# Attention outputs transposed by TensorE, five row buffers for the first norm, and two projections moved into the prologue

## What was changed

The 32 DMA transposes of `YG` go. TensorE transposes four 128 x 128 tiles into a fill bank (a new pass kind, `yt`, four a group), and ScalarE copies them into `REG`; the last quarter of group 7 is done inside the merge. The first sequence's norm reads its rows from five buffers (three `XIN`, two `TST`) in place of three. The lambda vectors are loaded late, and their arithmetic stands at the end of the prologue. The q and k projections of group 1 move from group 0's units into the prologue's end, between the row maxima, for both sequences. The weights of group 1 wait for eight normed rows of the first sequence.

```diff
-PASS_PARTS = {"q": 4, "k": 4, "v": 8, "ks": 1, "gi": 1, "gm": 1, "gr": 1, "mt": 1}
+PASS_PARTS = {"q": 4, "k": 4, "v": 8, "ks": 1, "gi": 1, "gm": 1, "gr": 1, "mt": 1, "yt": 1}
...
+        lag = 3.3 if g < 4 else 6.3
+        plan += [(36 + (b + 1) * (2 * b + 3) + lag, ("yt", g, b, 0, 0)) for b in range(3)]
+        if g >= 1:
+            plan += [((3.3 if g <= 4 else 6.3), ("yt", g - 1, 3, 0, 0))]
     if s < 8:
         qk = [st for c in range(4) for kind in "qk" for st in proj(kind, s, c)]
-        plan += spread(qk, 0.5, 35.5)
+        if s >= 2:
+            plan += spread(qk, 0.5, 35.5)
...
-    tail += rest[:6] + [("gm", 0, 1, 2, 0)] + rest[6:9] + [("gm", 0, 1, 3, 0)] + rest[9:]
-    return out + [("fill", st) for st in tail]
+    tail += [st for c in range(2) for st in proj("qk"[c], 1, 0)]
+    nxt = [st for c in range(1, 4) for kind in "qk" for st in proj(kind, 1, c)]
+    for i, st in enumerate(rest):
+        tail.append(st)
+        if i in (5, 8):
+            tail.append(("gm", 0, 1, 2 + (i > 5), 0))
+        tail += nxt[24 * i // 28:24 * (i + 1) // 28]
+    return out + [("fill", st) for st in tail] + [("lam", 0)]
...
+    XFIRST = XIN + TST
...
+        if what == "n" and seq == 0:
+            e.wait_ge(s_xf[k % 5], 16 * (k // 5 + 1))
+            return XFIRST[k % 5]
...
     def program_pe(e):
         e.wait_ge(s_const, 32)
-        e.wait_ge(s_cset, 6)
...
+        def y_transposes(seq, g, b, bank):
+            psb = ps[:, bank, :].bitcast(BF16)
+            if g < 4:
+                e.wait_ge(s_fin, 128 * seq + 16 * g + 8 + 2 * b + 2)
+            else:
+                e.wait_ge(s_dy, 32 * seq + 8 * (g - 4) + 2 * b + 2)
+            for t in range(4):
+                ins = e.transpose(out=psb[:, t * 128:(t + 1) * 128], in_=YG[g % 2][:, 4 * b + t, :], identity=ident[:])
+            return ins
...
                     if step == 1:
-                        e.wait_ge(s_yt, 256 * (seq + 1))
                         e.wait_ge(s_fin, 128 * (seq + 1))
+                        y_transposes(seq, 7, 3, MBANK[1][0]).then_inc(s_yt, 1)
+                    if step == 2:
+                        e.wait_ge(s_ytc, seq + 1)
...
     def program_act(e):
-        e.wait_ge(s_cset, 6)
-        e.activation(out=lams[:, 2:4], in_=lams[:, 0:2], func=AF.Exp).then_inc(s_clam, 1)
+        e.wait_ge(s_cset, 3)
...
+        def y_copy(seq, g, b, bank):
+            return e.activation(out=REG[1 - seq % 2][:, g, b * 512:(b + 1) * 512],
+                                in_=ps[:, bank, :].bitcast(BF16)[:, 0:512], func=AF.Copy)
...
+                elif kind == "lam" and seq == 0:
+                    e.wait_ge(s_lam, 2)
+                    e.activation(out=lams[:, 2:4], in_=lams[:, 0:2], func=AF.Exp).then_inc(s_clam, 1)
...
+                if g == 1 and seq == 0:
+                    e.wait_ge(s_hn, 8)
...
-        def y_rows(seq, g, hf):
-            if g < 4:
-                e.wait_ge(s_fin, 128 * seq + 16 * g + 12 + 4 * hf)
-            else:
-                e.wait_ge(s_dy, 32 * seq + 8 * (g - 4) + 4 + 4 * hf)
-            e.dma_start_transpose(out=REG[1 - seq % 2][:, g, hf * 1024:(hf + 1) * 1024].rearrange("p (t n) -> p t n", n=128),
-                                  in_=YG[g % 2][:, 8 * hf:8 * hf + 8, :].rearrange("p t d -> p (t d)")
-                                  ).then_inc(s_yt, 16)
...
-        for k in range(2):
-            load_rows("n", 0, k)
+        load_rows("n", 0, 0)
         e.dma_start(out=GA[:], in_=g_pre.partition_broadcast(128)).then_inc(s_ga, 16)
         e.dma_start(out=ident[:], in_=c_ident).then_inc(s_const, 16)
-        e.dma_start(out=lamt[:], in_=lamv.partition_broadcast(128)).then_inc(s_lamt, 16)
+        for k in range(1, 5):
+            load_rows("n", 0, k)
         e.dma_start(out=negtri[:], in_=c_negtri).then_inc(s_const, 16)
-        for k in range(2, 6):
-            load_rows("n", 0, k)
```

More of the change, by code:

```diff
@@ L277, in row_loads @@
 def row_loads(nseq):
-    out = [("n", 0, k) for k in range(16)]
+    out = []
     for seq in range(nseq):
@@ L359, in build @@
     ar.reset(work)
[L360 to L363, removed]
     QK = [[ar.alloc("qk", [128, T], BF16) for _ in range(4)] for _ in range(2)]
@@ L378, in build @@
     rlam = [ar.alloc("rlam", [128, 2], F32) for _ in range(2)]
+    dy_mark = ar.mark()
+    lamt = ar.alloc("lamt", [128, 256], F32)
+    lamp = ar.alloc("lamp", [128, 128], F32)
+    lams = ar.alloc("lams", [128, 4], F32)
+    ar.reset(dy_mark)
     dY = ar.alloc("dY", [128, 16, 128], F32)
@@ L411, in build @@
     s_x = [sem("rows_loaded_%d" % i) for i in range(3)]
+    s_xf = [sem("first_rows_loaded_%d" % i) for i in range(5)]
+    s_lam = sem("lam_ready")
     s_ga = sem("mixer_gain_loaded")
@@ L438, in build @@
     s_dy = sem("diff_outputs")
-    s_yt = sem("y_transposed")
+    s_yt = sem("last_y_transposed")
+    s_ytc = sem("last_y_copied")
     s_wm = [sem("merge_weights_%d" % i) for i in range(2)]
@@ L654, in program_pe @@
                                            start=False, stop=True)
+                    elif pk == "yt":
+                        ins = y_transposes(seq, g, a, bank)
                     else:
@@ L831, in program_act @@
                                      func=AF.Copy).then_inc(s_eact, 1)
+                    elif pk == "yt":
+                        y_copy(seq, g, a, bank).then_inc(s_eact, 1)
                     else:
@@ L843, in program_act @@
                 e.activation(out=SB_[i % 2][:], in_=ps[:, banks[3], :], func=AF.Sigmoid).then_inc(s_sg, 1)
+                if step == 0:
+                    e.wait_ge(s_yt, seq + 1)
+                    y_copy(seq, 7, 3, MBANK[1][0]).then_inc(s_ytc, 1)
             for k in range(16):
@@ L889, in program_dve @@
         e.memset(ln08[:], float(np.log(0.8))).then_inc(s_cset, 1)
[L890 to L900, removed]
         def norm_rows(seq, k):
             kk = 16 * seq + k
-            x_k = XIN[LOAD[("n", seq, k)] % 3]
+            x_k = XFIRST[k % 5] if seq == 0 else XIN[LOAD[("n", seq, k)] % 3]
             if k == 0:
@@ L950, in program_dve @@
                     block_sum(0, what // 2)
+                elif kind == "lam" and seq == 0:
+                    e.wait_ge(s_lamt, 16)
+                    lamtv = lamt[:].rearrange("p (a b d) -> p a b d", a=2, b=2)
+                    e.tensor_tensor(out=lamp[:].rearrange("p (a d) -> p a d", a=2), in0=lamtv[:, :, 0, :],
+                                    in1=lamtv[:, :, 1, :], op=ALU.mult).then_inc(s_lam, 1)
+                    e.wait_ge(s_lam, 1)
+                    e.tensor_reduce(out=lams[:, 0:2], in_=lamp[:].rearrange("p (a d) -> p a d", a=2), axis=AX.X,
+                                    op=ALU.add).then_inc(s_lam, 1)
+                    e.wait_ge(s_clam, 1)
+                    e.scalar_tensor_tensor(out=neglam[:], in0=lams[:, 3:4], scalar=-0.2, in1=lams[:, 2:3],
+                                           op0=ALU.add, op1=ALU.subtract).then_inc(s_lam, 1)
                 elif kind == "fin":
@@ L958, in program_dve @@
                     e.wait_ge(s_pv, seq * NU + CHUNK_END[ch])
-                    if ch % 16 == 0 and 8 * seq + g >= 2:
-                        e.wait_ge(s_yt, 32 * (8 * seq + g - 1))
+                    if ch % 16 == 0 and g >= 2:
+                        made(e, seq, ("yt", g - 2, 3, 0, 0))
                     e.reciprocal(out=r[:], in_=acc[:, :, lc]).then_inc(s_rl, 1)
@@ L972, in program_dve @@
                         f = 32 * seq + 8 * (g - 4) + c
+                        e.wait_ge(s_lam, 3)
                         e.tensor_scalar(out=rlam[c % 2][:], in0=r[:], scalar1=neglam[:, 0:1], scalar2=None,
@@ L1157, in max_rows @@
                             in_=mrow[a][hf][8 * r:8 * r + 8, :]).then_inc(s_md[g % 2][a][hf], 16)
-        def y_rows(seq, g, hf):
-            if g < 4:
-                e.wait_ge(s_fin, 128 * seq + 16 * g + 12 + 4 * hf)
-            else:
-                e.wait_ge(s_dy, 32 * seq + 8 * (g - 4) + 4 + 4 * hf)
-            e.dma_start_transpose(out=REG[1 - seq % 2][:, g, hf * 1024:(hf + 1) * 1024].rearrange("p (t n) -> p t n", n=128),
-                                  in_=YG[g % 2][:, 8 * hf:8 * hf + 8, :].rearrange("p t d -> p (t d)")
-                                  ).then_inc(s_yt, 16)
-        def load_rows(what, seq, k):
+        def load_rows(what, seq, k):
+            if what == "n" and seq == 0:
+                if k >= 5:
+                    e.wait_ge(s_hn, k - 4)
+                e.dma_start(out=XFIRST[k % 5][:], in_=x[0, k * 128:(k + 1) * 128, :]).then_inc(s_xf[k % 5], 16)
+                return
             i = LOAD[(what, seq, k)]
@@ L1171, in load_rows @@
                 rows_used(e, i - 3)
+            else:
+                e.wait_ge(s_hn, 16)
             if what == "f":
@@ L1175, in load_rows @@
             e.dma_start(out=XIN[i % 3][:], in_=src[seq, k * 128:(k + 1) * 128, :]).then_inc(s_x[i % 3], 16)
-        for k in range(2):
-            load_rows("n", 0, k)
```

(15 more changed lines are left out.)

## What the kernel has to compute

```python
h = rms_norm(x, g_pre)
proj = h @ w_in                                   # 1024 -> 5120
mq, mk, mv, dq, dk, dv, ga, gb = split(proj)
ya = moba_attention(mq, mk, mv)                   # 8 heads of 64, blocks of 256: own block + top 3 past blocks
lam = exp(sum(lam_q1 * lam_k1)) - exp(sum(lam_q2 * lam_k2)) + 0.2
yb = diff_attention(dq1, dq2, dk1, dk2, dv, lam)  # 4 heads: softmax(1) - lam * softmax(2), causal, ALiBi
yb = rms_norm(yb, g_sub, 1e-5) * 0.8
merged = sigmoid(ga) * (ya @ w_branch_a) + sigmoid(gb) * (yb @ w_branch_b)
x = x + rms_norm(merged @ w_out, g_post)
h = rms_norm(x, g_fpre)
x = x + rms_norm((silu(h @ w_gate) * (h @ w_up)) @ w_down, g_fpost)
```

## Where the time went without the edit

| what | before |
|---|---|
| median of 3 runs | 2897.2 us (2889.44 to 3046.5) |
| the profiled execution's own time, and its span | 2896.03 us, 2894.5 us |
| spans of the 8 cores | 2861.0 to 2894.5 us |
| TensorE matmuls busy | 2651.7 us, 92% |
| VectorE busy | 1520.9 us, 53% |
| ScalarE busy | 1407.8 us, 49% |
| share of the chain that ended last: TensorE, VectorE, issue, ScalarE, DMA | 74%, 10%, 7%, 4%, 4% |

### Its profile

The page is one execution under the profiler, slowest core; times in us unless marked ns, Lnnn a source line. Parts: engine busy times, 40 slices in busy tenths (PEclk is TensorE's granted clock), DMA queues, the critical chain, the costliest instruction groups (busy, mean ns, idle before and its releaser), DMA issues.

```text
span 2894.5 us, 57402 instructions; the slowest of 8 cores (2861.0 to 2894.5 us)
## 1 busy us (share of the span) xinstructions
PE 2651.7 (92%) x18866; PEld 1510.0 (52%) x19104; DVE 1520.9 (53%) x3002; ACT 1407.8 (49%) x2846; POOL 190.6 (7%) x230
## 2 busy tenths in 40 slices
PE   3799999888899999999989999998989998999998
PEld 2366666666544444444445666666664444444444
DVE  4677677777433833233237777777773355112212
ACT  5366577677622854145124656677773245112111
POOL 0000000100010011001000000000001100110100
PEclk8699899999999999999988988999989999999999
DMA  6110221502242698456420211113034336863632
GB/s 144 25 23 21 24 24 20 46 13 38 53 44 23 213 178 134 107 107 112 90 56 3 39 24 24 24 13 38 10 42 70 39 105 186 115 103 106 82 46 95
DMA packets 262787, 192.41 MB, mean 66 GB/s; under 512 B 141610, under 2 KB 232236, under 8 KB 262508
## 3 DMA queue, kind: packets, MB, share of 16 engines
q0 software_dynamic: 199712, 87.05, 25.2%
q1 hardware_dynamic: 62796, 101.69, 11.9%
HBM read 233.52 MB, written 33.55 MB: 92 GB/s over the span
## 4 chain that ended last, share of the span: by engine, by line
PE 74%; DVE 10%; issue 7%; ACT 4%; DMA 4%; DVEq 0%; SPq 0%; ACTq 0%; POOL 0%; POOLq 0%
PE ps L730 20%; PE ps L743 10%; PE ps L650 8%; PE ps L677 8%; PE ps L612 7%; PE ps L563 6%; PE ps L587 5%; DVE pmax L1011 5%; PE ps L692 4%; PE ps L619 3%; DMA xin<-x 2%; ACT junk L753 1%; DVE tst L880 1%; PE ps L566 1%; PE ps L653 1%
## 5 line engine op out<-in xcount | busy, mean ns | idle before, releaser
L1011 DVE TENSOR_REDUCE pmax<-ps 128x1 f32<-128x512 f32 (+3 forms) x1280 | 753.0, 607 | 278.1 <-PE ps L650 172.7
L796 ACT ACTIVATE pbf<-ps 128x512 bf16<-128x512 f32 (+1 forms) x1152 | 641.0, 572 | 378.1 <-PE ps L563 231.5
L730 PE MATMUL ps<-reg,wgu 128*128 128x512 bf16 x2756 | 612.1, 381 | 3.4 <-DMA wgu<-w_up 0.3
L650 PE MATMUL ps<-qk,qk 80*128 80x512 bf16 (+3 forms) x1280 | 463.8, 367 | 62.7 <-DVE pmax L1011 35.1
L563 PE MATMUL ps<-qk,qk 82*128 82x256 bf16 (+1 forms) x2304 | 464.2, 277 | 4.1 <-DMA qk<-mrow 3.6
L730 PEld LDWEIGHTS ps<-reg,wgu 128*128 128x128 bf16 x2816 | 275.2, 98 | 329.9 <-issue 5.8
L587 PE MATMUL ps<-vv,pbf 128*128 128x65 bf16 (+1 forms) x4352 | 394.0, 212 | 21.1 <-ACT pbf L796 12.5
L587 PEld LDWEIGHTS ps<-vv,pbf 128*128 128x128 bf16 x4352 | 312.4, 100 | 66.0 <-issue 34.9
L1071 DVE TENSOR_TENSOR actT<-ps,sg 128x512 bf16<-128x512 f32 x176 | 121.7, 691 | 404.9 <-PE ps L730 390.8
L612 PE MATMUL ps<-reg,wsl 128*128 128x512 bf16 x920 | 284.3, 393 | 34.0 <-DVE pmax L1011 14.9
L743 PE MATMUL ps<-Wd,actT 128*128 128x512 bf16 x1380 | 303.1, 379 | 6.2 <-DVE actT L1071 4.7
(11 more groups left out here) (99 smaller groups left out, 2355.0 us busy)
## 6 DMA issues: line engine op xcount, KB each, us to landing
xin<-x SPq DMA_DIRECT2D x64, 512.0 KB, 4.3
wgu<-w_gate POOLq DMA_DIRECT2D x44, 512.0 KB, 7.9
wgu<-w_up POOLq DMA_DIRECT2D x44, 512.0 KB, 9.9
x1s<-tst SPq DMA_DIRECT2D x32, 512.0 KB, 3.1
xin<-x1s SPq DMA_DIRECT2D x32, 512.0 KB, 3.8
y<-tst SPq DMA_DIRECT2D x32, 512.0 KB, 2.9
wsl<-w_in POOLq DMA_DIRECT2D x48, 256.0 KB, 6.9
Wd<-w_down POOLq DMA_DIRECT2D x22, 512.0 KB, 12.9
```

The source lines that it names most:

```text
L650: ins = e.matmul(ps[:, bank, 0:k1 - 512 * pc], lhsT=q[0:80, b * 128:(b + 1) * 128], rhs=kx[0:80, 512 * pc:k1], start=True, stop=not diagonal)
L730: ins = e.matmul(ps[:, b0 + up, :], lhsT=wg[:, kc, w0:w0 + 128], rhs=h2T[:, kc, cs], start=(kc == 0), stop=(kc == 7))
L796: e.activation(out=PBF[us % NPB][:, 0:w], in_=ps[:, us % 3, 0:w], func=AF.Exp).then_inc(s_exp, 1)
L1011: e.tensor_reduce(out=pmax[a][:, b, pc:pc + 1], in_=ps[:, bank, 0:nk], axis=AX.X, op=ALU.max).then_inc(s_edve, 1)
```

## Expected

The prediction took TensorE, busy 92% of the span, as the bound. Its terms, -12 - 14 + 19 = -7 us, were rounded to -11 for a higher granted clock: 2886 us, range 2866 to 2906.

## On the chip

Slower: a run takes 1.1% more time than it did.

The ratio of the kernel after to the kernel before is 1.0106, with a 95% interval of 1.0066 to 1.0145: about 30 us more. The profiled execution took 2929.88 us; the spans of its eight cores are 2921.0, 2918.5, 2928.3, 2908.8, 2896.2, 2911.7, 2919.5 and 2904.9 us, on average 2913.6 us. Before, the average was 2876.5 us. They are of one profiled execution of each kernel; the four executions of the kernel after have mean spans of 2909.3 to 2917.0 us, so differences of a few us between two kernels are within the scatter.

What follows compares the result with a forecast made beforehand.

Steps and rivals of the forecast that it cites:

- three terms, two gains and a cost: Whole kernel: start minus 12 us, moved projections minus 14 us, transposes on TensorE plus 19 us.
- 15 us of matmuls: Transposes on TensorE: 64 passes of four 128-column matmuls, at 0.23 us for four, add 15 us.
- 4 us of waits: Transpose passes: waits on the three shared PSUM banks add some 4 us.
- a better clock: Whole kernel: a higher granted clock once the start is denser, taking the sum from minus 7 to minus 11 us.
- warning case: Transpose passes: each holds a bank until ScalarE has copied it; 64 stalls of 0.5 us add 32 us, about 2915 us.
- a gain of 14 us: Group 1's q and k projections moved to the prologue's end: half their time credited, two sequences, minus 14 us.
- partly hidden: Prologue's end: VectorE busy 22.81 of 25 us, so the projections' 14.5 us per sequence are half credited as gain.
- not 12: Start: lambda off the path gains 7 us, five rows in flight gain 5 of 7.59 us; minus 12 us.
- The chain: Start: all engines' first work waits for lambda, landing at 14.3 us; first normed row at 20.27 us, then a 7.59 us row load.

## Afterwards

### Why the prediction was wrong

The prediction was 2886 us (2866 to 2906), slightly faster; the kernel became 1.06% slower. It was a sum of three terms, two gains and a cost, and all three were too kind.

**The transposes on TensorE are the main cause: 28 us by themselves, 40 us beside the rest of the change, not 19.** With them put back on the DMA and the other two parts kept, the mean span fell from 2913.6 to 2873.2 us, just under the 2876.5 us of the kernel before; with them alone on the kernel before it rose by 27.8 us. The prediction had 15 us of matmuls (64 passes of four, at 0.23 us) and 4 us of waits. What it was right about: the DMA transposes were off the path, nothing was won by taking them away, and the new work sits on the engine that bounds attention. The step that failed is the price of a pass. The 0.23 us are the time from one row of four matmuls to the next row in a dense stream; a pass among other work takes more. In the kernel after, TensorE's transposes read (times, busy us, mean ns of one | idle us before them, and what ended it):

```profile
L560 PE MATMUL ps<-ident,yg 128*128 128x128 bf16 x256 | 25.5, 224 | 5.5 <-DVE pmax L1057 4.2
```

That is 25.5 us busy, not 15; each matmul counts to its own end here, so its neighbours share a part of it. Then come the waits and the clock. Between the kernel with the DMA transposes back and the kernel after, groups 1 to 7 of the two sequences are 38.0 us apart (means of the cores):

- TensorE's busy time in them is 29.7 us longer (1008.3 to 1038.0 us) and its idle time 8.2 us (116.7 to 124.9 us). Its waits for ScalarE's copies of the passes come to 8.9 us.
- Part of the busy time is TensorE's clock. The price of low clock shows in two cores of the kernel after, in group 1 of sequence 1, which run the same program. Core 0:

```profile
core 0: us, PE busy (x) PEld busy (x) DVE busy (x) ACT busy (x) POOL busy (x), PEclk, DMA share, GB/s
1630.80:1721.40 90.60, 82.32 (x802) 55.94 (x800) 60.31 (x137) 54.95 (x100) 2.60 (x4) 0.87 0.15 25
```

Core 2, the same group:

```profile
core 2: us, PE busy (x) PEld busy (x) DVE busy (x) ACT busy (x) POOL busy (x), PEclk, DMA share, GB/s
1655.10:1738.50 83.40, 73.16 (x796) 50.21 (x800) 59.97 (x137) 54.73 (x101) 2.68 (x4) 1.00 0.16 28
```

A granted 0.87 over 90.6 us is 24 us at 1.2 GHz, and the group is 7.2 us longer: 0.3 us for each us at the lower level. (The same comparison of cores over groups 1 to 7 of all eight profiled kernels gives 0.23 to 0.32.) In groups 1 to 7 the kernel after has 111.8 us at 1.2 GHz, and 80.6 us with the DMA transposes back. At 0.3 that is some 9 of the 38 us. So an estimate from these rows is 20 us for the passes' own work on TensorE, 8 us for waiting and 9 us for the clock. The first was put at 15 us, the second at 4 us, and the third was not in the sum as a cost at all: the forecast took off 4 us for a better clock.

The clock's part is not the passes' alone. With the passes alone on the kernel before, groups 1 to 7 got 26.1 us longer, with 8.5 us less at 1.2 GHz. At equal clock this pair too comes to 29 us. The 9 us of clock came only where the moved projections and the new start stood beside the passes.

Two cuts show that neither the number of transposes nor the length of the copy is the whole price. With three of the four transposes left out of each pass, and the copy kept at its size, 14 of the 40 us went in the profiled execution, and 9 over four executions. With ScalarE's copies cut from 0.597 to 0.177 us, 26 of the 40 us went, but at 0.3 more than half of that was clock, with 65.3 us at 1.2 GHz. At full clock, in group 3, four passes cost 2.0 us in the mean of the cores; the first cut gave back 0.3 and the second 0.4 of it. What the rest consists of no run took apart.

The prediction's warning case, 64 passes each stalling a bank for 0.5 us, named a wait that is there, but at 32 us it was too large: the next user of a bank waited for a copy 18 times on the slowest core, 11.0 us in all. The forecast put all waits at 4 us, beside the remark that ScalarE is busy 49% of the whole span. In group 3 of attention ScalarE is busy 54.37 of 76.00 us, and it works in order: in group 0 a copy of 0.59 us stood behind an exponential, and TensorE waited 0.76 us for the bank.

**The moved projections gained nothing and cost some 4 to 7 us; a gain of 14 us was credited.** With group 1's q and k back in group 0 the mean span fell by 6.9 us in the profiled execution, by 4.6 us over all executions, and by 3.7 us in the stretches that the move touches. The step that failed is "partly hidden", with half of the matmuls' time credited as gain: the 14.5 us of matmuls lengthened the prologue of sequence 1 by 11.5 us (52.9 to 64.4 us), so only 3 us were hidden behind VectorE's reductions. And group 0 gave back 8.1 us in sequence 0 and 10.4 us in sequence 1, not 14.5, in good part because of the clock. Group 0 of sequence 0 in the kernel after, on core 2:

```profile
core 2: us, PE busy (x) PEld busy (x) DVE busy (x) ACT busy (x) POOL busy (x), PEclk, DMA share, GB/s
130.50:213.00 82.50, 76.52 (x722) 55.11 (x723) 58.79 (x134) 45.31 (x83) 1.34 (x2) 0.73 0.01 2
```

On core 6, the same work:

```profile
core 6: us, PE busy (x) PEld busy (x) DVE busy (x) ACT busy (x) POOL busy (x), PEclk, DMA share, GB/s
129.90:200.10 70.20, 62.49 (x722) 47.24 (x723) 56.70 (x134) 45.08 (x85) 1.39 (x2) 0.93 0.01 2
```

Where the clock held, at 0.93, group 0 lasted 70.2 us, 12.9 us less than the mean of 83.1 us before. Where it fell to 0.73 it lasted 82.5 us, and the move gave back next to nothing. Half of the cores were of each kind, and the slowest core sets the time. So the higher clock that was hoped for from a denser start came in the start only: the prologue of sequence 0 had 35.8 us at 1.2 GHz in place of 50.4 (means of the cores), but group 0 behind it had 27.3 in place of 10.6.

**The five row buffers and the late lambda gave 4 to 5 us, not 12.** The last v projection of group 0 was copied 5 us earlier; with the projections back in group 0, so that the prologues hold the same matmuls, the prologue was 3.8 us shorter than before (119.1 for 122.9 us). The chain was read rightly: the lambda load went off the path, and the first row was normed 11.6 us earlier. But the next wait behind it was not looked for. TensorE waits for both constants before its first transpose, and the mask's load had moved behind five rows: it landed at 18.9 us, so TensorE's first transpose came 2.2 us earlier on the mean of the cores (19.0 for 21.2 us), not 11.6. With the mask loaded first, TensorE started at 11.8 us and the prologue fell by another 2.8 us, until it met the load of the weights.

Together: taking out the transposes gives back 40 us and taking out the moved projections 7, and the kernel after is 37 us longer, so some 10 us were won elsewhere: 4 to 5 by the rows, and some 5 that no run took apart, 3 of them behind attention.

The Trainium skill, in VectorE: DVE Perf Modes, section Rules for kernel authors, advises to transpose 128x128 tiles on TensorE where a PSUM destination will do, and with the DMA crossbar otherwise. This case differs: in the kernel before, the DMA transposes landed in 3.3 us each (median) and the chain that ended last does not go through them, while TensorE's passes, on the engine that bounds attention, cost 40 us. The measurement decides here: what counted is which engine was free.

What stays open is why the clock falls where it does. In groups 1 to 7 the same passes went with 111.8 us at 1.2 GHz in the kernel after, with 92.2 us when only the mask's load was moved ahead of the rows, and with 86.6 us when they alone were put into the kernel before, which has 95.1 us without any. It is not all chance of one execution: by each core's mean granted clock over the whole span, four executions of the kernel after had 219 to 235 us at 1.2 GHz, and two with the DMA transposes back 186 and 190 us. Shorter copies gave the least low clock, 65.3 us in groups 1 to 7; that TensorE's waits lower the clock would fit this, but it is not shown, since no run changed the clock alone.

### What to carry to other kernels

Work that an idle engine does off the path cost nothing here, and moving it onto the bounding engine was a loss, however cheap its instructions looked. Price a pass through shared PSUM banks by more than its matmuls in a dense stream: add its own gaps, the time until the emptying engine's in-order queue reaches it, and perhaps the clock. Measured here, at equal clock, it was about twice those matmuls (29 for 15 us). When a load is taken off a startup path, look for the next wait on the same engine, and at what the new order of the queue puts last.

### What the hardware showed that was not expected

Cores running the same program on the same kind of data fall into distinct lengths for the same group, 70 to 71 or 81 to 83 us for group 0 of sequence 0 and 83, 87 or 91 us for group 1 of sequence 1, by how long TensorE's clock was granted at 1.2 GHz. A denser stretch ahead did not protect the next one: on core 2 the prologue's tail, with the extra matmuls, ran at a granted 0.93 (102 to 127 us), and the group behind it ran at 0.73. On all eight cores the tail ran at 0.90 to 0.95; group 0 behind it ran at 0.73 to 0.75 on four of them and at 0.90 to 0.93 on the other four.
